# One gather group of a pair of experts divided around the transposes between up and down products

## The diff under test

For 14 of the 16 pairs (`pair_unit` with `more`, pairs 1 to 14) the first three gather groups of the next pair stand after the products `l` = 3, 4 and 5; before, all four stood after `l` = 2, 3, 4 and 5. The fourth group now stands in `turn_hidden`: the products of its sub-blocks j = 0, 1 ahead of the wait for `hh` and the transposes, those of j = 2, 3 behind the transposes and ahead of the wait for `ht`. ScalarE copies that fourth group after its SiLU instead of before it. Pairs 0 and 15 are as they were.

```diff
--- before.py
+++ after.py
@@ -483,9 +483,9 @@
             act.wait_ge(xr_last, 1)
             nc.scalar.activation(xb[:, 1, NT - 1], xn[:, NT - 1], ACT.Copy).then_inc(xb1_last, 1)
 
-            def gathered(u, p):
-
-                for kc in range(KT // 4):
+            def gathered(u, p, first=0, last=KT // 4):
+
+                for kc in range(first, last):
                     act.wait_ge(gat_done, u * (KT // 4) + (kc + 1))
                     nc.scalar.activation(xg[p][:, 4 * kc:4 * kc + 4], ps[:, 6 + kc % 2].rearrange("p (k n) -> p k n", k=4),
                                          ACT.Copy).then_inc(xg_done, 1)
@@ -514,8 +514,9 @@
                 for q in (1, 2):
                     u = w * 2 + q
                     first_products(u)
-                    gathered(u + 1, 1 - q % 2)
+                    gathered(u + 1, 1 - q % 2, 0, KT // 4 - 1)
                     silu(u)
+                    gathered(u + 1, 1 - q % 2, KT // 4 - 1)
                     high_y(u)
             silu(PAIRS - 1)
             high_y(PAIRS - 1)
@@ -688,18 +689,19 @@
                     last = nc.tensor.matmul(ps[tile, bank], lhs[:, tile], w, start=first, stop=end, skip_group_check=True)
                 return last
 
-            def gather(u, first, last_kc):
+            def gather(u, first, last_kc, js=(0, 1, 2, 3)):
 
                 for kc in range(first, last_kc):
                     pe.wait_ge(sel_ready, u + 1)
                     pe.wait_ge(xg_done, u * (KT // 4) + (kc + 1))
-                    for j in range(4):
+                    for j in js:
                         k = 4 * kc + j
                         for n in range(NT):
                             for b in range(3):
                                 last = nc.tensor.matmul(ps[:, 6 + kc % 2, j * P:(j + 1) * P], xb[:, b, n, k * P:(k + 1) * P],
                                                         selb[:, n], start=(n == 0 and b == 0), stop=(n == NT - 1 and b == 2))
-                    last.then_inc(gat_done, 1)
+                    if js[-1] == 3:
+                        last.then_inc(gat_done, 1)
 
             def added(u):
 
@@ -733,11 +735,17 @@
                                                 start=first, stop=end)
                 last.then_inc(used, 1)
 
-            def turn_hidden(u):
+            def turn_hidden(u, more=False):
+
+                last_kc = slice(KT // 4 - 1, KT // 4)
+                if more:
+                    gather(u + 1, last_kc.start, last_kc.stop, (0, 1))
                 pe.wait_ge(h_done, u + 2)
                 for j in range(EK):
                     last = nc.tensor.transpose(ps[:, 0, j * P:(j + 1) * P], hh[:, j * P:(j + 1) * P], ident)
                 last.then_inc(htr_done, 1)
+                if more:
+                    gather(u + 1, last_kc.start, last_kc.stop, (2, 3))
                 pe.wait_ge(ht_ready, u + 1)
 
             def down(u, c, s=None):
@@ -779,10 +787,10 @@
                 gate_up(u, p, 1, s)
                 for l in range(2, 2 * KX):
                     gate_up(u, p, l, s)
-                    if more and l < 2 + KT // 4:
+                    if more and 3 <= l < 3 + KT // 4 - 1:
                         pe.wait_ge(selt_done, u + 1)
-                        gather(u + 1, l - 2, l - 1)
-                turn_hidden(u)
+                        gather(u + 1, l - 3, l - 2)
+                turn_hidden(u, more)
                 back(u, u + 2 if more else u + 1, s)
 
             pe.wait_ge(xb0_ready, NT)
```

## What the kernel has to compute

```python
def expert_block(args):
    xblk, e = args
    h = jax.nn.silu(xblk @ w_gate[e]) * (xblk @ w_up[e])
    return h @ w_down[e]

xt = rmsnorm(h, norm2_g).reshape(n, d)           # all in float32
xb = xt[buf_tok].reshape(n_blocks, MOE_BLOCK, d)  # tokens gathered by expert
yb = lax.map(expert_block, (xb, block_e))
y = jax.ops.segment_sum(yb.reshape(p, d) * buf_w[:, None], buf_tok, num_segments=n)
```

## Where the time went without the edit

| | before |
|---|---|
| median of 3 runs | 2348.56 us (2348.43 to 2356.39) |
| the profiled execution: its own time | 2350.37 us |
| its span in the profile | 2348.6 us |
| TensorE busy with matmuls (PE) | 2223.1 us, 95% |
| VectorE (DVE), ScalarE (ACT), GpSimd (POOL) busy | 507.8, 412.2, 525.2 us |
| read from HBM | 525.99 MB, 226 GB/s over the span |
| loads into the ring | 384 of 1024 KB, median 8.6 us from issue to landing |

### Its profile

One profiled execution on the slowest core, in us unless ns is written; L12 is line 12 of the kernel. 1 busy time (PEld: TensorE's weight loads), 2 busy tenths in 40 slices (PEclk: granted clock), 3 DMA queues, 4 the chain that ended last, 5 costly groups with the idle time before them and its releaser, 6 DMA issues.

```text
span 2348.6 us, 37550 instructions
## 1 busy us (share of the span) xinstructions
PE 2223.1 (95%) x15322; PEld 1482.9 (63%) x15322; DVE 507.8 (22%) x884; ACT 412.2 (18%) x501; POOL 525.2 (22%) x218
## 2 busy tenths in 40 slices
PE   6999999999999999999985999999999999999995
PEld 5878788878888888888873544444444444444432
DVE  4042104100000000050043321222222221222224
ACT  3221112222222222121150100000000000000002
POOL 2444444434444444444431000000000000000000
PEclk8999999999999999999987999999999999999998
DMA  5223222222322332245303799999999999999996
GB/s 203 99 90 99 90 92 94 86 87 99 97 91 97 98 98 96 93 169 206 125 24 151 319 387 375 373 386 376 386 384 382 379 389 371 375 382 384 382 389 258
DMA packets 89714, 532.00 MB, mean 227 GB/s; under 512 B 10240, under 2 KB 11264, under 8 KB 38528
## 3 DMA queue, kind: packets, MB, share of 16 engines
q1 hardware_dynamic: 87408, 527.47, 59.0%
q10 hardware_dynamic: 2192, 2.75, 0.4%
HBM read 525.99 MB, written 4.19 MB: 226 GB/s over the span
## 4 chain that ended last, share of the span: by engine, by line
PE 92%; DVE 3%; issue 2%; ACT 1%; DMA 1%; DVEq 0%; SPq 0%; ACTq 0%
PE ps L688 29%; PE ps L567 12%; PE ps L568 12%; PE ps L569 12%; PE ps L700 8%; PE ps L584 4%; PE ps L585 4%; PE ps L586 4%; PE ps L762 3%; PE ps L763 2%; DMA ring<-in_expert_w_dram 1%; PE ps L650 1%; DVE h L1180 1%; PE ps L643 1%; PE ps L715 1%
## 5 line engine op out<-in xcount | busy, mean ns | idle before, releaser
L334 POOL TENSOR_TENSOR wl<-raw,wh 128x1024 fp32r<-128x1024 f32 x208 | 502.5, 2416 | 659.9 <-ACT wh L394 581.2
L688 PE MATMUL ps<-ring,xg 128*32 128x512 f32 (+1 forms) x4096 | 460.3, 594 | 5.0 <-DMA ring<-in_expert_w_dram 2.4
L567 PE MATMUL ps<-xh,wh 128*128 128x512 f32 x1024 | 401.3, 392 | 11.7 <-ACT sg L431 5.7
L568 PE MATMUL ps<-xl,wh 128*128 128x512 f32 x1024 | 400.4, 391 | 0.0
L569 PE MATMUL ps<-xh,wl 128*128 128x512 f32 x1024 | 400.2, 391 | 0.0
L394 ACT ACTIVATE wh<-raw 128x1024 fp32r<-128x1024 f32 x184 | 195.3, 1061 | 784.8 <-PE ps L569 679.7
L688 PEld LDWEIGHTS ps<-ring,xg 128*32 128x32 f32 x4096 | 141.2, 110 | 255.6 <-issue 246.9
L688 PE MATMUL ps<-ring,ht 128*32 128x512 f32 (+1 forms) x2048 | 229.9, 594 | 13.0 <-DVE ht L1169 12.5
L567 PEld LDWEIGHTS ps<-xh,wh 128*128 128x128 f32 x1024 | 193.4, 189 | 53.4 <-issue 12.0
L569 PEld LDWEIGHTS ps<-xh,wl 128*128 128x128 f32 x1024 | 193.5, 189 | 40.5
L568 PEld LDWEIGHTS ps<-xl,wh 128*128 128x128 f32 x1024 | 193.6, 189 | 40.1
(11 more groups left out here) (216 smaller groups left out, 1633.0 us busy)
## 6 DMA issues: line engine op xcount, KB each, us to landing
ring<-in_expert_w_dram SPq DMA_DIRECT2D x384, 1024.0 KB, 8.6
raw<-in_mixer_w_dram SPq DMA_DIRECT2D x208, 512.0 KB, 3.5
xnat<-in_x_dram SPq DMA_DIRECT2D x4, 1024.0 KB, 11.6
h<-in_x_dram SPq DMA_DIRECT2D x4, 1024.0 KB, 6.4
out_dram<-h SPq DMA_DIRECT2D x4, 1024.0 KB, 4.0
g1bc<-in_norm_g_dram SPq DMA_DIRECT2D x1, 1024.0 KB, 8.2
g2bc<-in_norm_g_dram SPq DMA_DIRECT2D x1, 1024.0 KB, 4.7
fgbc<-in_final_g_dram SPq DMA_DIRECT2D x1, 1024.0 KB, 17.7
```

The source lines that it names most:

```text
L334: nc.gpsimd.tensor_tensor(wl[:, s], raw[:, c], wh[:, s].bitcast(F32), ALU.subtract).then_inc(lo_done, 1)
L567: nc.tensor.matmul(o, whi, ah[:, k], start=(k == 0), stop=False)
L568: nc.tensor.matmul(o, whi, al[:, k], start=False, stop=False)
L688: last = nc.tensor.matmul(ps[tile, bank], lhs[:, tile], w, start=first, stop=end, skip_group_check=True)
```

## Forecast, written ahead of the run

It took TensorE to set the time, with the transfers limiting the gain. Net 2.93 - 1.2, about 1.75 us in 14 pairs, 24.5 us, gave 2324 us; 5 us allowed for ring waits made 2329 us, range 2321 to 2341 us.

## On the chip

Change in run time: -1.3%.

| | before | after |
|---|---|---|
| median | 2348.84 us (2348.43 to 2356.39, 4 runs) | 2320.01 us (2318.74 to 2322.67, 4 runs) |
| ratio after to before | | 0.9871, 95% interval 0.9849 to 0.9893 |
| the profiled execution: its own time, its span | 2350.37, 2348.6 us | 2320.79, 2319.0 us |
| PE busy, share of the span | 2223.1 us, 95% | 2217.2 us, 96% |
| read from HBM | 525.99 MB | 525.99 MB |

The change makes the kernel 28.8 us faster. The profile puts the gain into the 14 pairs that were changed. Up to the first of them the two kernels run alike (1342.98 and 1342.50 us). From there to the start of the last pair the old kernel takes 2271.16 - 1342.98 = 928.2 us and the new one 2242.19 - 1342.50 = 899.7 us. That is 66.30 and 64.26 us a pair, 2.04 us less in each and 28.5 us in the 14. The two profiled spans differ by 2348.6 - 2319.0 = 29.6 us, so 1.1 us of it lies outside these pairs.

The account below looks back on a forecast made before the run.

Parts of the forecast that it names:

- TensorE sets the time, and its two waits between up and down products are what can be gained: Between last up and first down product: nearly all of TensorE's 1.86 us idle a pair, 0.88 us for hh, 0.79 for ht.
- A gather among up products costs 2.93 us: Among the up products: a step with a gather takes 6.36 us, without 3.43 us, so moving one saves 2.93 us.
- The stretch between up and down grows from 2.32 to 3.5 us, by 1.2 us: Last up to first down product: half gather 1.4 us, transposes 0.66, other half 1.4, so 1.2 us more a pair.
- The transfers leave hardly any slack, so 0.35 us a pair goes to waits for the ring: Weight loads: DMA 97% busy, some 63.7 us of work against a 63.95 us pair; ring waits allowed 5 us in all.
- Three ring waits in twelve pairs: Weight loads before the change: TensorE waited for the ring three times, 2.8 us in all; such waits should grow.
- A pair takes 65.70 us: Pair before the change: brings its weights in 65.70 us at 385 GB/s; the new pair would be 63.95 us.
- The rival, a slower kernel at 2365 us because the transfers give no shorter pair: Up-product savings return as ring waits, up-to-down stretch stays 1.2 us longer: 17 us slower; chance 0.02 for over 0.5% slower.

## Looking back

### Why the prediction was right in its direction and missed its range

The main cause of the gain is that one gather group of 48 products was moved from among the up products, where it cost 2.92 us, into two waits of TensorE, where it costs 0.88 us. TensorE had stood still for 0.88 us until `hh` was written and for 0.79 us until `ht` was; with half a group in each, both waits are gone in all 14 changed pairs. A pair fell from 66.30 to 64.26 us, which makes 28.5 us in 14 pairs, against 28.8 us by the medians of the whole kernel. Leaving the group out of the old kernel altogether (63.38 us a pair) shows both prices. Putting the whole group ahead of the transposes (2331.65 us) or behind them (2332.40 us) leaves one wait open and gives back about 12 us of the gain. So moving the group brings 15 to 17 us and dividing it the other 12 or so. Where the first three groups stand has no part in it: with them at their old places and the fourth divided a pair took 64.22 us.

The forecast was 2329 us, 2321 to 2341 us, most likely faster. The kernel took 2320.01 us: faster as forecast, and 1 us under the range. Point by point:

- *TensorE sets the time, and its two waits between up and down products are what can be gained.* Right. It was busy for 64.43 of 66.29 us of a full pair, and after the change for 64.08 of 64.27 us.
- *A gather among up products costs 2.93 us.* Right: with it left out a pair is 2.92 us shorter.
- *The stretch between up and down grows from 2.32 to 3.5 us, by 1.2 us.* This term was mis-sized: it grew to 3.16 us, by 0.84. The forecast added the lengths of rows, 1.4 + 0.66 + 1.4. But a row's length holds the tail of its last matmul, which overlaps the next row when that need not wait. In the timeline after the change the first half starts at 1569.72, the transposes at 1571.07, the second half at 1571.52 and the first down product at 1572.95: 1.35 + 0.45 + 1.43 = 3.23 us, of which 0.07 lies before the last up product's end. The 0.36 us too much in 14 pairs are 5.0 us, the first half of the miss. Without them the forecast's own sum is 2.93 - 0.84 = 2.09 us a pair and 29.3 us in all, against 28.8 measured.
- *The transfers leave hardly any slack, so 0.35 us a pair goes to waits for the ring.* Wrong, and 5 us of the miss. The 14 changed pairs show no such wait, before or after. The step behind it took a DMA share of 97% at 385 GB/s for 97% of what the transfers can do, and so a floor of 63.7 us a pair. With two thirds of the gather products taken away the same bytes went in 60.47 us a pair at 416 GB/s; only there TensorE waited for the ring (27.4 us in 14 pairs). So the new pair of 64.26 us stood 3.8 us above what the transfers need.
- *Three ring waits in twelve pairs* was read as a sign of lateness spread over the pairs. All three lay in the last one, which has no gathers and so uses up its weights faster: 402 GB/s over its first 34.8 us, against 383 GB/s over a full pair.
- *A pair takes 65.70 us.* That mean included the short last pair; a full one takes 66.30 us, so the step of the forecast that set the new pair against the transfers began from a pair that was 0.6 us too short.
- *The rival, a slower kernel at 2365 us because the transfers give no shorter pair*, needed that same floor and fell with it.

These chain rows show how to read the lengths (start us, us, what; "issue" is time in which the engine waited for nothing that the profile shows). First the kernel before, then the kernel after:

```profile
1572.28 7.05 PE ps L688 x64
1579.33 0.02 issue
1579.36 0.76 DVE hh L1164
1580.12 0.04 issue
1580.16 0.67 PE ps L739 x4
1580.83 0.02 issue
1580.86 0.70 DVE ht L1169
1581.56 0.04 issue
```

```profile
1562.79 7.00 PE ps L689 x64
1569.79 1.45 PE ps L701 x24
1571.24 0.44 PE ps L745 x4
1571.68 1.34 PE ps L701 x24
1573.02 0.98 PE ps L689 x6
```

In the chain each piece ends where the next begins, so these rows may be added. Before: 0.02 + 0.76 + 0.04 + 0.67 + 0.02 + 0.70 + 0.04 = 2.25 us, of which only 0.67 is TensorE's. After: 1.45 + 0.44 + 1.34 = 3.23 us, all of it TensorE's. The difference, 0.98 us, is above the 0.84 us from the timeline, mainly because the chain sets the start of a product that follows other products 0.07 us later (1573.02 against 1572.95) and ends the up products before at 1579.33 instead of 1579.28. The kernel without the group puts the cost at 0.88 us, between the two. The transposes are the same four instructions, but count 0.67 us when VectorE waits for their end and 0.44 us when more products follow.

The Trainium skill, TensorE: Matmul & The Clock Gate, section "Step-by-step: what each phase is for", says that the drain of one matmul overlaps the fill of the next. By that rule the trace agrees: 0.67 us against 0.44 us for the same work.

For the transfers, the Trainium skill, Perfetto Trace Analysis, section "Identifying the Most-Contended Engine", says to judge DMA by HBM utilization "instead of occupancy (since 16 DMA engines make occupancy misleading)". The runs bear this out: the occupancy stood at 0.97 at 383 and at 392 GB/s, while with two thirds of the gather products taken away the transfers ran at 418 GB/s.

### What to carry to other kernels

When an engine that is busy 95% of the time has two short waits with work of its own between them, independent work of about the same length belongs in both: divide it. Price the inserted work by start-to-start times of neighbouring rows or by the chain, since the length of a row holds a tail that overlaps the next row. And a busy share of the transfers near 1 is no floor: look for waits on them in the very stretch that is changed, and not in a count over a longer one, or take work away from the compute engine and see where the time stops falling.

### What the runs showed of the hardware that was not expected

The DMA share and the rate do not move together. The same 24 loads of 1 MB in a pair (25.2 MB) were moved at 383 GB/s with a share of 0.97 in the kernel before, at 392 with 0.97 in the changed one, at 398 with 0.99 in the old one without its fourth gather group, and at 418 with 1.01 in the changed one with a third of the gather products. Share times window is the time that the packets themselves took: 0.97 x 66.29 = 64.3 us, 62.3, 62.7 and 1.01 x 60.45 = 61.1 us. So at the highest rate the same packets took less engine time than at the lowest, not more. Over 820 us of the run with a third of the products nearly every slice reads 416 to 421 GB/s, and six of 40 read 392 to 400:

```profile
GB/s 416 420 420 420 418 418 420 420 418 418 418 418 420 400 417 419 418 419 419 392 420 420 418 420 419 396 421 419 419 419 419 396 420 420 419 418 419 398 420 419
...
DMA packets 46794, 341.24 MB, mean 416 GB/s; under 512 B 5196, under 2 KB 5196, under 8 KB 5196
```

A load then took a median of 13.4 us from issue to landing, against 8.7 us in the kernel after, so more loads were under way at a time. Why the packets' own time shrinks was not tried, and stays open.

The Trainium skill, DMA: Bandwidth & Descriptors, section "Where 436 GB/s comes from", puts the ceiling of the ports at 435 GB/s and says that for loads from HBM a limit of about 358 GB/s a core, half of an HBM stack's rate, binds. Here, with one core running, 393 GB/s were sustained by the changed kernel and 416 GB/s by the one with a third of the gather products; the measurement decides, and it stands near the first figure and above the second.
